# Moving the x scaling of a hybrid decoder step from GpSimd to VectorE, and loading x_sample in one transfer

### What is the reference?

```python
h = rmsnorm(x, g_pre)
proj = einsum('btd,dn->btn', h, w_in)
q_pre, k_pre, v_a, o_pre, za, ig_pre, fg_pre, u, vb, zb, ga, gb = split_columns(proj)
...                                              # mLSTM: gates ig, lf give m, C, n and y_a
vb_n = layernorm(vb, ln_g, ln_b)
y_b = spatial_gating(u, vb_n, w_s, b_s) * silu(zb)
merged = sigmoid(ga) * (y_a @ w_pa) + sigmoid(gb) * (y_b @ w_pb)
y = x + rmsnorm(merged @ w_out, g_post)
# rmsnorm(x, g) = x * rsqrt(mean(x*x) + EPS) * g
```

### What does the change do?

Three edits. The 32 rows of x_sample come in one transfer on ScalarE's queue instead of a quarter there and three quarters on SP's queue, and TensorE's filling run ahead of the first transposes is 16 matmuls instead of 8 (each is two passes in the profile). The 16 multiplications of `xT` by `r_row` go from GpSimd, in one run, to VectorE, one ahead of each `lower_x`, in the loop over pairs 4 to 7. The wait for the stores of `gmn` goes from ScalarE to VectorE, and ScalarE's wait for `g_set` is dropped, as ScalarE now waits for VectorE's products, which come after.

```diff
@@ load_pair (SyncE)
-                if first and c == 1:
-                    sp.dma_start(xt[0:S, 2, D // 4:], xs_v[:, D // 4:]).then_inc(x_in[1], 16)
@@ TensorE
         pe.transpose(ps[:, 6, 0:KT], g_rows16[:], ident[0:KT, 0:KT]).then_inc(par_t, 1)
-        idle_run(8)
+        idle_run(16)
 
         def turn_x(k):
             if k % CK == 0:
-                pe.wait_ge(x_in[k // CK], 32 if k == CK else 16)
+                pe.wait_ge(x_in[k // CK], 16)
@@ ScalarE
-        act.dma_start(xt[0:S, 2, QUARTERS[0]], xs_v[:, QUARTERS[0]]).then_inc(x_smp_in, 16)
+        act.dma_start(xt[0:S, 2, :], xs_v).then_inc(x_smp_in, 16)
...
         v_body(1, second=True)
-        act.wait_ge(m_out, 32)
-        act.wait_ge(g_set, 1)
         with act.Fori(2, 4) as i:
             v_body(i)
@@ VectorE
+        def scaled_x(k):
+            nc.vector.tensor_tensor(xT[:, ds(k, 1), :].squeeze(1), xT[:, ds(k, 1), :].squeeze(1), r_row[:],
+                                    ALU.mult).then_inc(x_ev, 1)
...
                     if scale:
+                        scaled_x(k)
                         lower_x(k)
                     split_lo(V0 + 1 + s + 2 * i, c)
...
+        dve.wait_ge(m_out, 32)
         with dve.Fori(2, 4) as i:
             v_body(i, scale=True)
@@ GpSimd
         nc.gpsimd.tensor_tensor(rx[:], stat[:], half[:], ALU.pow).then_inc(x_rstd, 1)
-        pool.wait_ge(r_step, 4)
-        for k in range(KT):
-            nc.gpsimd.tensor_tensor(xT[:, k, :], xT[:, k, :], r_row[:], ALU.mult).then_inc(x_ev, 1)
         pool.wait_ge(g_rows, 1)
```

### Where does the old version spend its time?

The page is one execution under the profiler, slowest core; times in us unless marked ns, Lnnn a source line. Parts: engine busy times, 40 slices in busy tenths (PEclk is TensorE's granted clock), DMA queues, the critical chain, the costliest instruction groups (busy, mean ns, idle before and its releaser), DMA issues. The chain is left out here.

```text
span 1466.2 us, 31047 instructions
## 1 busy us (share of the span) xinstructions
PE 1446.1 (99%) x11045; PEld 1424.2 (97%) x11045; DVE 880.7 (60%) x1472; ACT 625.8 (43%) x890; POOL 212.6 (15%) x360
## 2 busy tenths in 40 slices
PE   9899999999999999999999999999999999999996
PEld 8899999999999999999999999999999999999996
DVE  7876655564443447676767676767767544545444
ACT  6444433333333334444445454545454433333442
POOL 4500000002000000404141414141312000000000
PEclk9999999999999999999999999999999999999998
DMA  8475655557555568596969696969696665655553
GB/s 246 119 229 155 177 166 161 162 153 232 183 182 173 180 181 223 158 305 170 298 178 294 183 296 178 292 179 297 173 297 159 218 182 176 177 179 186 173 159 141
DMA packets 311285, 292.13 MB, mean 199 GB/s; under 512 B 82928, under 2 KB 297528, under 8 KB 310608
## 3 DMA queue, kind: packets, MB, share of 16 engines
q1 hardware_dynamic: 292080, 242.99, 58.4%
q0 software_dynamic: 19088, 48.58, 9.9%
q10 hardware_dynamic: 80, 0.07, 0.0%
HBM read 266.12 MB, written 25.44 MB: 199 GB/s over the span
## 5 line engine op out<-in xcount | busy, mean ns | idle before, releaser
L1091 DVE TENSOR_TENSOR wlo<-raw,whi 128x1024 fp32r<-128x1024 f32 x416 | 506.9, 1222 | 503.8 <-ACT whi L827 501.5
L827 ACT ACTIVATE whi<-raw 128x1024 fp32r<-128x1024 f32 x416 | 439.2, 1058 | 667.0 <-PE ps L460 638.7
L458 PE MATMUL ps<-xh,whi 128*128 128x288 f32 x2304 | 683.2, 297 | 0.0
L459 PE MATMUL ps<-xl,whi 128*128 128x288 f32 x2304 | 682.0, 296 | 0.0
L460 PE MATMUL ps<-xh,wlo 128*128 128x288 f32 x2304 | 679.0, 295 | 0.0
L458 PEld LDWEIGHTS ps<-xh,whi 128*128 128x128 f32 x2304 | 433.5, 188 | 4.8 <-issue 2.5
L459 PEld LDWEIGHTS ps<-xl,whi 128*128 128x128 f32 x2304 | 433.1, 188 | 0.4
L460 PEld LDWEIGHTS ps<-xh,wlo 128*128 128x128 f32 x2304 | 432.8, 188 | 0.0
L458 PE MATMUL ps<-yh,whi 128*128 128x288 f32 x768 | 228.1, 297 | 0.6 <-DVE yl L1110 0.6
L459 PE MATMUL ps<-yl,whi 128*128 128x288 f32 x768 | 227.6, 296 | 0.0
L460 PE MATMUL ps<-yh,wlo 128*128 128x288 f32 x768 | 226.6, 295 | 0.0
(11 more groups left out here) (362 smaller groups left out, 1047.3 us busy)
## 6 DMA issues: line engine op xcount, KB each, us to landing
raw<-in_w_in_dram SPq DMA_DIRECT2D x320, 512.0 KB, 3.9
raw<-in_w_pb_dram SPq DMA_DIRECT2D x32, 512.0 KB, 3.5
Cin<-in_state_mlstm_C_dram POOLq DMA_DIRECT2D x16, 1024.0 KB, 8.5
Xb<-in_state_mlstm_C_dram SPq DMA_DIRECT2D x256, 64.0 KB, 3.7
out_dram<-Cin POOLq DMA_DIRECT2D x16, 1024.0 KB, 6.1
raw<-in_w_pa_dram SPq DMA_DIRECT2D x32, 512.0 KB, 3.5
raw<-in_w_out_dram SPq DMA_DIRECT2D x32, 512.0 KB, 3.5
bcs<-rows_d POOLq DMA_DIRECT2D x8, 304.0 KB, 3.7
```

The source lines that it names most:

```text
L458: nc.tensor.matmul(out, whi[:, c, kk, cols], mh_[:, k, :], start=(k == 0), stop=False)
L459: nc.tensor.matmul(out, whi[:, c, kk, cols], ml_[:, k, :], start=False, stop=False)
L827: nc.scalar.activation(whi[:, c], raw[:, c], ACT.Copy).then_inc(hi_ready, 1)
L1091: nc.vector.tensor_tensor(wlo[:, c], raw[:, c], whi[:, c].bitcast(F32), ALU.subtract).then_inc(lo_ready, 1)
```

### What were the times without the change?

| | |
|---|---|
| median of 3 executions | 1467.97 us (1467.71 to 1469.32) |
| profiled execution, its time / its span | 1467.71 / 1466.2 us |
| busy in the span: PE, DVE, ACT, POOL | 1446.1, 880.7, 625.8, 212.6 us |
| mean granted TensorE clock | 0.995 |
| PE busy, 60 to 64 us / 64 to 68 / 68 to 72 / 72 to 76 / 76 to 80 | 4.00, 1.96, 1.11, 4.00, 4.00 us |
| granted clock in the same stretches | 1.00, 1.00, 0.79, 0.79, 1.00 |
| matmul instructions in the same stretches | 32, 15, 6, 27, 33 |
| split of a chunk: ACT `whi` L827, DVE `wlo` L1091 | 1058, 1222 ns |
| ACT `xh` L866, DVE `xl` L1222, median of 16 | 426, 450 ns |
| POOL `xT` times `r_row` L1744, x16 | 52.4 to 69.3 us |

### Faster or slower?

New time over old: 1.0059, so slower.

The kernel got slower. The changed kernel takes 1476.87 us (median of 5, 1476.48 to 1478.81), the kernel before 1468.25 us in the same comparison: ratio 1.0059, 95% interval 1.0046 to 1.0074. That is 8.6 us more; forecast were 2.4 us less.

The account below looks back on a forecast made before the run. The prediction took TensorE, busy 99% of the span, to bound the kernel. It summed 1467.97 - 6.5 (gap and slow clock) + 1.7 (start) + 2.5 (waits in the serial loop) = 1465.6 us, range 1462.3 to 1469.2 us.

Parts of the forecast that it names:

- What bounds the kernel: Whole kernel: TensorE, busy 99% of the span, so only its idle time and its slow stretches count.
- The gap of 4.93 us goes, 6.5 us come back: TensorE's gap at 65.9 us: without GpSimd's multiplications the gate chain is 6 us shorter; gap and slow clock return 6.5 us.
- The start costs 1.7 us: Kernel start: eight more filling matmuls delay first transposes by 2.1 us, 0.43 us wait for x absorbed: plus 1.7 us.
- VectorE and ScalarE run in series in pairs 4 to 7, at 14.7 us a pair: Pairs 4 to 7: about 3.07 us a chunk plus 2.4 us once a pair, 14.7 us against TensorE's 13.3 us.
- The four terms of a chunk: Serial loop, pairs 4 to 7: wlo 1.14, product 0.49, xh 0.35, whi 1.06, about 3.07 us.
- TensorE waits about 2.5 us for it in all: Pairs 4 to 7: splits enter with 1 to 2 us lead, lose 1.4 us in three pairs; TensorE waits 2.5 us.
- The way to the other side: gmn stores land as late, TensorE 5 us ahead, lead gone; serial loop costs 6 us, slow clock: 1470.5 us; slower 0.12.

### Why was the prediction wrong?

The main cause of the 8.6 us: the multiplication of each row block of xT was put into VectorE's order directly ahead of the lower part of the same block and behind the weight split of the block before. ScalarE needs the product before it can make that block's high part and the next weight split, and VectorE needs both of these before it can go on. So the two engines took turns, at 15.1 us for a pair (four chunks) where TensorE needs 13.3 us, and TensorE ran dry. With the same products issued one block earlier, and VectorE's loop written out for it, the kernel took 1464.14 us beside 1469.06 us for the kernel before (ratio 0.9967), where the change as made gives 1.0059. With the loop only written out and the order kept, the ratio was 1.0064.

The rate alone is not all of the lateness. By an estimate from these two rates, four pairs at 15.07 instead of 13.27 us make 7.2 us. But TensorE, 4.6 us ahead, would have begun pair 8 at about 129.1 us, and the last block of the normalised x was done at 142.7 us, 13.6 us late. The loop also started late: TensorE was done with chunk 0 of pair 4 at about 78.8 us, and the split that overwrites it began at 83.97 us, after the store of m (`gmn`) had landed and the first block was made. The kernel with the products ahead started its loop as late (first product at 83.15 us) but took 1.87 us for a chunk, made the time up, and kept one wait of 1.9 us, behind a late load of weights; the serial loop could make up nothing. No run moved the start alone, so how the loss divides between start and rate is not shown.

- *What bounds the kernel:* right. TensorE was busy 99% of the span, and the difference of the spans, 11.3 us, is TensorE's waits and slow clock.
- *The gap of 4.93 us goes, 6.5 us come back:* right. It was forecast that VectorE's gate chain would be about 6 us shorter without GpSimd's multiplications beside it; it went from 17.1 to 11.1 us, and the gap is gone. At 75 us TensorE was 4.6 us ahead of before, which is 6.5 less the 1.9 us of the start. With the products off GpSimd and issued one block ahead, the kernel took 1464.14 us; with the new start alone and the products still on GpSimd, 1469.59 us: 5.4 us between them. The Trainium skill ("SBUF — State Buffer", section "SBUF: two separate sides") says that VectorE and GpSimd share one pair of ports, which a GpSimd instruction, or a VectorE instruction in a two-port mode or (against a GpSimd instruction that reads SBUF) with two SBUF inputs, takes for itself. The trace agrees on the gate chain: a tensor_scalar on 8x288 in SBUF took 0.80 us beside GpSimd and 0.36 us without it, and the copy of 32x128 out of PSUM for the turned results 0.57 us for two in either kernel. The weight split, which has two SBUF inputs, shows nothing of it in its own length: 1.21 and 1.20 us beside GpSimd, 1.22 us on average.
- *The start costs 1.7 us:* not refuted, not confirmed. The forecast took 2.1 us for the filling; in the trace the first transposes come 2.6 us later (9.61 instead of 7.03 us), and the split of pair 3, chunk 0, is 1.9 us later; the start alone measured 0.5 us more, between 0.4 us less and 2.4 us more.
- *VectorE and ScalarE run in series in pairs 4 to 7, at 14.7 us a pair:* the mechanism was right, the rate a little low: 15.07 us. The four terms of a chunk add up to 3.04 us, not to the 3.07 us used, and a chunk took 3.16 us.
- *TensorE waits about 2.5 us for it in all, as the splits have 1 to 2 us of lead and lose 1.4 us in each of three pairs:* this is the step that failed. TensorE waited 11.8 us. The loss between 75 and 148 us is 15.9 us, in waits of 3.4, 1.6 and 6.8 us and about 4 us of the slow clock behind them. The forecast counted the lead of the weight splits only, and put no slow clock beside its waits. But the loop makes two other things that are due earlier. All 16 blocks of the normalised x are due at the first chunk of pair 8; the last is made with the split for that pair's fourth chunk, which is three chunks of 3.2 us later. Before, the last `xl` ended at 133.3 us and pair 8 began at 133.7 us: the lead was 0.4 us, and it could be read from the trace. And ScalarE copies a V result only behind all four splits of the next pair in its queue, while TensorE wants it after the second chunk of that pair. So the lead was gone at the first of these copies, one pair after the loop began, and what the serial loop was late by went into the time. When TensorE was let wait for the normalised x chunk by chunk, its wait of 6.8 us for it went, and the waits for the copies grew from 5.0 to 9.2 us: the deadlines stand close behind one another, and relaxing one gave nothing that could be measured. With only half of the products in series, the waits were 5.1 us, and the time 1470.10 us beside 1468.82 us. (The terms of the forecast's sum give 1465.7 us, not 1465.6; this changes nothing.)
- *The way to the other side:* it had been named (the lead gone at once, a serial loop and a slow stretch of the clock), with 1470.5 us, and slower had a chance of 0.12. This is close to what came. Its premise held in part: the store of m released the loop 3.8 us earlier than before (first work at 83.0 instead of 86.8 us) and not as late as before, while TensorE was 4.6 us ahead. Its price, 6 us of waits, was half of the 11.8 us that came, as it too left out the earlier deadlines.

The Trainium skill ("GPSIMD Engine Reference", section 4.1 "Engine selection") gives elementwise work to VectorE, as GpSimd is about twice as slow with two inputs. The trace agrees on the instruction: 16.91 us for 16 on GpSimd, 0.45 us each on VectorE. Neither the cheaper instruction nor VectorE's load decided the time: the kernel with the same 16 products on VectorE, issued one block ahead, took 1464.14 us.

### What carries over to other kernels?

When work moves to an engine whose result another engine waits for, look at what stands ahead of it in the new engine's order, not at its length: 0.45 us of product behind a 1.2 us split made a loop of two engines 1.87 us a chunk or 3.16 us a chunk, by its place alone. Issue such a producer one step ahead, or in a stretch in which the engine waits anyway. Before a chain is called to have lead, list everything that it makes and when the bounding engine first wants each; the earliest deadline counts, and the end times in the trace of before show how much is left.

### What did the runs show that was not expected?

- A store of 64 values, transposed, from GpSimd's queue took 9.0 to 10.6 us from issue to landing over the eight traces; its neighbour with 8 values took 1.5 to 1.8 us. The 2.5 MB of broadcast loads behind it did not decide it: 9.0 us without them, and 9.0 us with them in the run with half of the products in series. It held ScalarE for 5.8 us before, and VectorE for 3.1 us after.
- The slow clock is not proportional to the wait. Before, 4.93 us of waiting were followed by 2.8 us at half the full clock (70.8 to 73.6 us); with the new start alone, 4.96 us were followed by 0.50 from 73.5 to 78 us. After, the stretch 98.6 to 102 us behind 3.43 us of waiting was at 0.59; with the products ahead, 96.9 to 100 us behind 1.85 us was at 0.72; and in the run with half of the products in series TensorE waited 1.0 us at about 94 us with the granted clock at 1.00 throughout the ten microseconds around it:

```profile
90.00:100.00 10.00, 8.96 (x69) 1.00 0.79 253
```
